# A burst of 60 dense TensorE products at the start of an 8-core transformer block kernel

## The chip, the cores and the metric

The kernel runs on the 8 cores of one Trainium2 chip. The chip has two dies: cores 0 to 3 and cores 4 to 7. All cores run the same program on different inputs, and no core waits for another. Each core has the engines PE (TensorE, products), DVE (VectorE), ACT (ScalarE), POOL (GpSimd) and SP, whose queue issues nearly all DMAs. The metric is the time on the device in microseconds of the slowest core, as the median of several runs.

## The reference

It is one layer of a diffusion transformer with two token mixers, in float32. 1024 latent tokens and 256 context tokens have 1024 features each.

```python
def reference(x, c, ctx, c_ctx, ada_w, ada_b, norm_g, w_in, b_gate, w_pool, pool_scale, q_norm_g, w_qb,
              kv_norm_g, w_kvb, w_proj_pool, w_proj_mla, w_out, final_g):
    ...
        shift, scale, gate = ada_params(c, ada_w[l], ada_b[l])      # silu(c) @ ada_w + ada_b, in three parts
        shift_c, scale_c, gate_c = ada_params(c_ctx, ada_w[l], ada_b[l])
        hx = rms_norm(x, norm_g[l]) * (1.0 + scale[:, None]) + shift[:, None]
        hc = rms_norm(ctx, norm_g[l]) * (1.0 + scale_c) + shift_c
        ux, gpx, qax, kvax, gmx, mpx, mmx = split_in(hx @ w_in[l])
        uc, gpc, qac, kvac, gmc, mpc, mmc = split_in(hc @ w_in[l])
        ...
        attn_x = block_attention(qn_x, qr_x, ...)                   # 16 heads, latents attend to all 1280 keys
        pool_x = pool_mix(ux, w_pool[l], pool_scale[l])
        ...
        x = x + gate[:, None] * merge_branches(pool_x, gpx, attn_x, gmx, mpx, mmx, b_gate[l],
                                               w_proj_pool[l], w_proj_mla[l], w_out[l])
    return rms_norm(x, final_g)
```

## The kernel before

Each core computes the output of its own 128 latent tokens. It needs the latent keys and values of all 1280 tokens, which it computes itself. The work is written out by hand, engine by engine, with semaphores between the engines; each engine runs its list in the order in which it is written.

**The stream.** The weights come in pieces of 128 x 2048 float32 (1 MB), in the order of `PIECES`, into five buffers `wraw`. The first pieces are `scale` 0 to 3 and the first two token tiles (`x` 0); the next is `shift` 0, and it goes into the buffer of `scale` 0 as soon as PE has used that. SP issues them with `piece`, after the constants `vt` and `ident`. For the products in fp32r (one pass instead of several) most pieces are split in a high part `whi`, which ACT makes (`high`), and a low part `wlo`, which POOL or DVE makes (`low_part`).

**The start.** PE first multiplies ones by ones `WARM_UP` times, 128 x 128, into a bank of PSUM that nobody reads. Each such product shows as two passes in the trace. Then it waits for the constants and computes the modulation, `ada(0)` to `ada(3)`, from the four `scale` pieces: 16 passes of 256 columns each, and in the next one a small turning of the rows that ACT copied out (`turn_rows`). DVE scales the key/value weights by it, ACT makes the high part `wx` and DVE the low part. PE turns the tokens (`turn_tokens`), ACT and DVE split them into `xTH` and `xTL`, and the first projection (`latents_of(0)`) needs those and `wx`.

**The front.** Up to about 140 us follow the other token tiles, the context weights, the `shift` part of the modulation, the own tokens' projections for the pooling mixer and the queries. Products, copies and splits of PE, ACT, DVE and POOL take turns there.

**The heads.** From about 140 to 340 us there are 16 steps, one for each attention head. In a step PE computes the scores (`scores`), DVE their maximum (`maximum`, out `nmax`), ACT the exponent into `E`, PE turns and applies them, and PE works on one or two units of the gate and output projections (`STEP_UNITS`), which fill the time. After the last head come the last projections and the final norm.

The names that the change touches: `E` (exponents, first written by the head steps), `zTH` and `zTL` (turned head outputs, first written in the head steps), `psT[1]` (a PSUM bank for turned tiles, first used by `turn_tokens`), and the heads of the lists of SP (L604, L605), DVE (L936 on) and PE (L1408 on).

Of the kernel before, what the change touches and what calls it, by code (L numbers as in the profile page):

```python
# [28 lines left out]
P = 128  # L29
# [8 lines left out]
BANK = 512  # L38
# [34 lines left out]
PW = 2048  # L73
NR = 5
NH = 4
WARM_UP = 14
XB = 4


# [182 lines left out]
def build_program(nc, k):  # L262
    with ExitStack() as ctx:
        def sb(name, shape, dt=F32, place=ctx):
            return place.enter_context(nc.sbuf_tensor(name, shape, dt))

        def sem(name):
            return ctx.enter_context(nc.semaphore(name))
# [96 lines left out]
        E = sb("E", [P, KEYS])  # L365
# [14 lines left out]
        zTH = sb("zTH", [P, HG, P], F32R)  # L380
        zTL = sb("zTL", [P, HG, P], F32R)
# [13 lines left out]
        psT = [ctx.enter_context(nc.psum_tensor(f"psT{b}", [P, BANK], F32)) for b in range(2)]  # L395
# [17 lines left out]
        lo_pool = sem("lo_pool")  # L413
        half_ps = sem("half_ps")
        eps_rdy = sem("eps_rdy")
        ones_rdy = sem("ones_rdy")
        act_step = sem("act_step")
        dve_step = sem("dve_step")
# [71 lines left out]
        def raw(p):  # L490
            return wraw[:, AT[p] % NR, :]
# [13 lines left out]
        def wait_used(eng, p):  # L505

            kind, j = p
            if kind in ("scale", "shift"):
                eng.wait_ge(rows_ps, j + 1 + 4 * (kind == "shift"))
            elif kind == "qn":  # L510
                eng.wait_ge(t_ps, T_AT["qn", 2 * j + 1] + 1)
            elif kind == "kb":
                eng.wait_ge(l_ps, L_END)
            elif p in HALF_AT:
                eng.wait_ge(half_ps, HALF_AT[p] + 1)
            elif kind == "wo":
                eng.wait_ge(r_ps, j - 1)
            else:
                last = {"qr": 1, "mix": 1}.get(kind, j if kind in ("u", "qa", "pm") else j // 2)
                eng.wait_ge(w_ps, W_AT[kind, last] + 1)  # L520
# [57 lines left out]
        @block.sync  # L578
        def _(sp):
            def piece(p):  # L580
                i = AT[p]
                if i >= NR:
                    kind, j = old = PIECES[i - NR]
                    if kind == "x":
                        sp.wait_ge(t_ps, 4 * (j + 1))
                        sp.wait_ge(ssq_rdy, 2 * (j + 1) + (j > 0))
                        if j == 0:
                            sp.wait_ge(xr_rdy, 1)
                    elif kind == "gate":
                        sp.wait_ge(gate_used, 2 * (j + 1))  # L590
                    else:
                        wait_used(sp, old)
                source = k.xk[p[1]] if p[0] == "x" else k.stream[STREAM_AT[p]]
                sp.dma_start(raw(p), source).then_inc(raw_in[i % NR], 16)

            def row_of(r):
                n = ROW_AT[r]
                if n == 0:
                    sp.wait_ge(hTL_rdy, 1)
                if n >= 2:  # L600
                    sp.wait_ge(w_free, W_AT[ROWS[n - 2]] + 1)
                sp.dma_start(row[:, n % 2, :], k.rows[n:n + 1, :].to_broadcast([P, BANK])).then_inc(row_in[n % 2], 16)

            sp.dma_start(vt[:], k.vt).then_inc(const_in, 16)  # L604
            sp.dma_start(ident[:], k.ident).then_inc(const_in, 16)  # L605
            for p in PIECES:
                if p == ("scale", 2):
                    sp.dma_start(wkv[:], k.wkv).then_inc(kv_in, 16)
                if p == ("x", 2):
                    sp.dma_start(xh[0:HALO_ROWS, :], k.xh).then_inc(halo_in, 16)  # L610
                if p == ("qr", 0):
                    sp.dma_start(kcs[:], k.kcs).then_inc(tab_in, 16)
                    sp.dma_start(cinv[:], k.cinv).then_inc(tab_in, 16)
                if p == ("gm", 2):
                    sp.wait_ge(l_ps, L_END)
                    sp.dma_start(wv[:], k.wv).then_inc(wv_in, 16)
                if p == ("mix", 0):
                    row_of(("mix", 0))
                    row_of(("mix", 1))
                if p[0] in ("mp", "mm") and p[1] % 2 == 0:  # L620
                    row_of((p[0], p[1] // 2))
                if p == ("gate", 3):
                    wait_used(sp, ("pp", 3))
                    sp.dma_start(gate[:], k.gate_b.to_broadcast([P, D])).then_inc(gate_in, 16)
                piece(p)
            sp.wait_ge(pv_ps, PAIRS)
            sp.dma_start(xo[:], k.xk[0][:, 0:D]).then_inc(end_in, 16)
            sp.dma_start(fg[:], k.final_g.to_broadcast([P, D])).then_inc(end_in, 16)
            for c, half_rdy in enumerate((out0_rdy, out1_rdy)):
                sp.wait_ge(half_rdy, 1)  # L630
                cc = slice(c * BANK, (c + 1) * BANK)
                sp.dma_start(k.out[:, cc], resg[:, cc]).then_inc(out_done, 16)
            sp.wait_ge(out_done, 32)
# [291 lines left out]
        def _(dve):  # L925
# [3 lines left out]
            def sub_hi(out, x, h):  # L929
                return tt(out, x, h.bitcast(F32), ALU.subtract)  # L930
# [12 lines left out]
                ).then_inc(cond_rdy, 1)  # L943
            dve.wait_ge(cond4H_rdy, 1)
            sub_hi(cond4[:, :, 2:4], cond[:], cond4[:, :, 0:2]).then_inc(cond4_rdy, 1)

            def turned_x(n):
                dve.wait_ge(t_hi, n + 1)
                sub_hi(xTL[:, n % XB, :], psT[n % 2][:], xTH[:, n % XB, :]).then_inc(t_free, 1)
# [394 lines left out]
        def _(pe):  # L1344
            mm = nc.tensor.matmul
# [60 lines left out]
            pe.wait_ge(ones_rdy, 1)  # L1406
            for _ in range(WARM_UP):
                mm(psT[1][:, 0:P], ones[:].to_broadcast([P, P]), ones[:].to_broadcast([P, P]), start=True, stop=True)  # L1408
            pe.wait_ge(const_in, 32)
            for m in range(4):  # L1410
                ada(m)
# [82 lines left out]
            p = ("qa", 0)  # L1494
# [37 lines left out]
            for n in range(HEADS // 4):  # L1532
                p = ("qn", n // 2)
                wait_raw(pe, p)
                ps = t_bank(T_AT["qn", n])
                for i in range(4):
                    for kt in range(QLT):
                        c = kt * D + (4 * (n % 2) + i) * NOPE
                        last = mm(ps[:, i * P:(i + 1) * P], raw(p)[:, c:c + NOPE], qnT[:, kt, :], start=(kt == 0),
                                  stop=(kt == QLT - 1))  # L1540
# [6 lines left out]
            p = ("qr", 0)  # L1547
            wait_raw(pe, p)
            for c in range(2):
                ps = w_bank(("qr", c))  # L1550
                for kt in range(QLT):
                    last = mm(ps[:], qnT[:, kt, :], raw(p)[:, kt * D + c * BANK:kt * D + (c + 1) * BANK],
                              start=(kt == 0), stop=(kt == QLT - 1))
# [13 lines left out]
            p = ("kb", 0)  # L1567
            wait_raw(pe, p)
            for n in range(HEADS // 4):
                ps = l_bank(L_Q + n)  # L1570
                pe.wait_ge(t_free, T_AT["qn", n] + 1)
                for i in range(4):
                    h = 4 * n + i
                    last = mm(ps[:, i * P:(i + 1) * P], raw(p)[:, h * KVL:(h + 1) * KVL], qnope[:, h, :], start=True,
                              stop=True)
# [164 lines left out]
            for a in range(2):  # L1740

                pe.wait_ge(w_free, W_AT["yT", a] + 1)
                for c in range(2):
                    p = ("wo", 2 * a + c)
# [139 lines left out]
```

## Time and profile before

| what | us |
|---|---|
| median of 3 runs | 379.51 (379.23 to 380.44) |
| profiled execution, slowest core (core 4) | 395.5 |
| profiled execution, fastest core | 384.7 |
| PE busy / DVE busy / ACT busy (core 4) | 358.1 / 247.6 / 200.9 |

The profiled execution is one run with the hardware profiler on, and its time is that from the first to the last instruction of a core; the median comes from runs without it. A matmul's end is modelled, so PE's busy time says that it had work, not that it ran at its peak. The granted clock is the share of TensorE's full 2.4 GHz: 0.50 is 1.2 GHz, and values between come from a stretch at another share or from a mean over two stretches. Where an instruction belongs to a helper, its line is that of the helper: L930 is DVE's subtraction for a low part, L667 ACT's copy.

### The profile page before, as it was taken

How to read it: one execution, taken by the hardware profiler on the slowest of the kernel's cores; microseconds unless marked ns; L12 is line 12 of the kernel's file. 1: busy time of each engine (PE TensorE's matmuls, PEld its weight loads, DVE VectorE, ACT ScalarE, POOL GpSimd, SP SyncE). 2: the span in 40 equal slices, each digit the busy share in tenths (PEclk: the TensorE clock that was granted, in tenths of full speed). 3: DMA queues.
4: the chain of work that ended last, by engine and by line, in shares of the span. 5: the costliest groups of instructions: out<-in, count | busy, mean ns of one | idle time of the engine just before them, and what ended most of it. 6: DMA issues, size and time to landing. Idle time of an engine off the chain costs nothing.

```text
span 395.5 us, 4947 instructions; the slowest of 8 cores (384.7 to 395.5 us)
## 1 busy us (share of the span) xinstructions
PE 358.1 (91%) x1948; PEld 300.1 (76%) x1948; DVE 247.6 (63%) x336; ACT 200.9 (51%) x274; POOL 140.2 (35%) x37
## 2 busy tenths in 40 slices
PE   5995969789799999999999999999999979879593
PEld 5345968677796788888989889889898869657483
DVE  0047688984898663575363455654629598683975
ACT  3035658553336682834653664565643654636152
POOL 0004346362530653504412440443224463228700
PEclk9797888999978878888888888889999999889799
DMA  7997456652082907985285157353660849544701
GB/s 180 311 334 246 159 214 214 238 215 108 3 301 80 306 3 236 295 256 184 94 239 197 30 201 239 106 196 123 212 240 22 290 176 303 191 165 119 305 2 53
DMA packets 11767, 73.03 MB, mean 185 GB/s; under 512 B 1568, under 2 KB 1696, under 8 KB 3552
## 3 DMA queue, kind: packets, MB, share of 16 engines
q1 hardware_dynamic: 11600, 72.18, 53.8%
q0 software_dynamic: 144, 0.52, 0.4%
q8 instruction: 16, 0.26, 0.3%
q14 instruction: 7, 0.06, 0.1%
HBM read 72.18 MB, written 0.52 MB: 184 GB/s over the span
## 4 chain that ended last, share of the span: by engine, by line
PE 62%; DVE 22%; issue 5%; DMA 5%; ACT 4%; POOL 0%; ACTq 0%; DVEq 0%; POOLq 0%
PE psW L257 8%; PE psW L259 8%; PE psW L258 8%; PE psT L1348 5%; DMA wraw<-in_stream 5%; PE psO L258 2%; PE psO L257 2%; PE psO L259 2%; PE psW L1424 2%; PE psS L1598 2%; PE psS L1601 2%; PE psS L1600 2%; PE psS L1602 2%; DVE wlo L572 2%; PE psS L1599 2%
## 5 line engine op out<-in xcount | busy, mean ns | idle before, releaser
L572 POOL TENSOR_TENSOR wlo<-wraw,whi 128x2048 fp32r<-128x2048 f32 x28 | 132.0, 4719 | 206.0 <-ACT whi L667 206.0
L667 ACT ACTIVATE whi<-wraw 128x2048 fp32r<-128x2048 f32 x45 | 85.5, 1908 | 13.0 <-DMA wraw<-in_stream 12.1
L572 DVE TENSOR_TENSOR wlo<-wraw,whi 128x2048 fp32r<-128x2048 f32 x17 | 44.4, 2616 | 19.1 <-ACT whi L667 19.0
L930 DVE TENSOR_TENSOR ptL<-psT,ptH 128x512 fp32r<-128x512 f32 (+1 forms) x48 | 27.2, 594 | 25.7 <-ACT ptH L667 25.7
L257 PE MATMUL psW<-whi,hTH 128*128 128x512 f32 (+1 forms) x88 | 37.6, 427 | 4.7 <-DVE gate L1251 2.4
L667 ACT ACTIVATE ptH<-psT 128x512 fp32r<-128x512 f32 (+1 forms) x48 | 23.7, 525 | 31.7 <-PE psT L1348 31.5
L259 PE MATMUL psW<-whi,hTL 128*128 128x512 f32 (+1 forms) x88 | 36.0, 409 | 0.0
L258 PE MATMUL psW<-wlo,hTH 128*128 128x512 f32 (+1 forms) x88 | 36.0, 409 | 0.0
L1179 DVE TENSOR_REDUCE nmax<-psS 128x1 f32<-128x1280 f32 x16 | 23.8, 1489 | 17.8 <-PE psS L1602 17.8
L1424 PE MATMUL psW<-wx,xTH 128*128 128x384 f32 x64 | 23.2, 420 | 7.6 <-DVE wx L930 4.2
L1348 PE MATMUL psT<-ident,E 128*128 128x128 f32 x160 | 24.9, 291 | 3.2 <-DVE ptL L930 3.2
L826 ACT ACTIVATE E<-psS,nmax 128x1280 f32<-128x1280 f32 x16 | 21.3, 1330 | 12.8 <-DVE nmax L1179 12.7
L257 PEld LDWEIGHTS psW<-whi,hTH 128*128 128x128 f32 x88 | 18.3, 208 | 8.7 <-issue 2.9
L1348 PEld LDWEIGHTS psT<-ident,E 128*128 128x128 f32 x160 | 19.8, 148 | 5.6 <-issue 4.3
L258 PE MATMUL psO<-ptL,ctokH 128*128 128x256 f32 x80 | 23.4, 293 | 0.0
L257 PE MATMUL psO<-ptH,ctokH 128*128 128x256 f32 x80 | 23.4, 292 | 0.0
L259 PE MATMUL psO<-ptH,ctokL 128*128 128x256 f32 x80 | 23.3, 292 | 0.0
L259 PEld LDWEIGHTS psW<-whi,hTL 128*128 128x128 f32 x88 | 18.3, 208 | 3.6
L1424 PEld LDWEIGHTS psW<-wx,xTH 128*128 128x128 f32 x64 | 14.3, 223 | 8.4 <-DVE wx L930 4.4
L258 PEld LDWEIGHTS psW<-wlo,hTH 128*128 128x128 f32 x88 | 18.3, 208 | 2.8
L1399 PE MATMUL psS<-wraw,cond 128*2 128x256 f32 x64 | 17.2, 431 | 3.2 <-issue 3.2
L1598 PE MATMUL psS<-cTH,qtH 128*128 128x512 f32 (+1 forms) x48 | 19.7, 409 | 0.0
(250 smaller groups left out, 835.7 us busy)
## 6 DMA issues: line engine op xcount, KB each, us to landing
wraw<-in_stream SPq DMA_DIRECT2D x58, 1024.0 KB, 6.4
wraw<-in_xk SPq DMA_DIRECT2D x5, 1024.0 KB, 13.0
row<-in_rows SPq DMA_DIRECT2D x6, 256.0 KB, 7.8
wv<-in_wv SPq DMA_DIRECT2D x1, 1024.0 KB, 10.9
wkv<-in_wkv SPq DMA_DIRECT2D x1, 768.0 KB, 12.7
win<-in_win POOLq DMA_DIRECT2D x1, 512.0 KB, 6.6
gate<-in_gate_b SPq DMA_DIRECT2D x1, 512.0 KB, 12.1
xo<-in_xk SPq DMA_DIRECT2D x1, 512.0 KB, 5.6
```

The source lines that it names most:

```text
L257: nc.tensor.matmul(out, ah, bh, start=first, stop=False)
L258: nc.tensor.matmul(out, ah, bl, start=False, stop=False)
L259: return nc.tensor.matmul(out, al, bh, start=False, stop=last)
L572: return engine.tensor_tensor(lo(p), raw(p), hi(p).bitcast(F32), ALU.subtract)
L667: return nc.scalar.activation(out, x, ACT.Copy, scale=scale)
L826: nc.scalar.activation(E[:], psS[:, 0:KEYS], ACT.Exp, bias=nmax[:, h:h + 1], accum_out=sums[:, h:h + 1]).then_inc(e_rdy, 1)
L930: return tt(out, x, h.bitcast(F32), ALU.subtract)
L1179: nc.vector.tensor_reduce(nmax[:, h:h + 1], psS[:, 0:KEYS], AX_X, ALU.max, negate=True).then_inc(nmax_rdy, 1)
L1348: return nc.tensor.transpose(out, x, ident[:])
L1399: last = mm(ps[0:2, 0:GD], cond[:, kt, :], raw(p)[:, w], start=(kt == 0), stop=(kt == KT - 1))
L1424: mm(ps[:, 0:2 * KVW], xTH[:, b, f], w[:, kt].rearrange("p a n -> p (a n)"), start=(kt == 0), stop=False)
L1598: mm(out, qtH[:, h, :], cTH[:, c], start=True, stop=False)
```

## The change

PE does 10 warm-up products instead of 14. SP fetches 640 columns of the first token tile into `E`, third in its queue. DVE copies 512 of them into `zTH` and 128 into `zTL`, in fp32r, when they have landed, and PE then multiplies the one by the other 60 times, each time into all 512 columns of `psT[1]`. Nobody reads the result. Then it goes on with the constants' wait and `ada(0)` as before.

```diff
--- before.py
+++ after.py
@@ -73,7 +73,8 @@
 PW = 2048
 NR = 5
 NH = 4
-WARM_UP = 14
+WARM_UP = 10
+BURST = 60
 XB = 4
 
 
@@ -413,6 +414,8 @@
         lo_pool = sem("lo_pool")
         half_ps = sem("half_ps")
         eps_rdy = sem("eps_rdy")
+        burst_in = sem("burst_in")
+        burst_rdy = sem("burst_rdy")
         ones_rdy = sem("ones_rdy")
         act_step = sem("act_step")
         dve_step = sem("dve_step")
@@ -603,6 +606,7 @@
 
             sp.dma_start(vt[:], k.vt).then_inc(const_in, 16)
             sp.dma_start(ident[:], k.ident).then_inc(const_in, 16)
+            sp.dma_start(E[:, 0:BANK + P], k.xk[0][:, 0:BANK + P]).then_inc(burst_in, 16)
             for p in PIECES:
                 if p == ("scale", 2):
                     sp.dma_start(wkv[:], k.wkv).then_inc(kv_in, 16)
@@ -944,6 +948,10 @@
             dve.wait_ge(cond4H_rdy, 1)
             sub_hi(cond4[:, :, 2:4], cond[:], cond4[:, :, 0:2]).then_inc(cond4_rdy, 1)
 
+            dve.wait_ge(burst_in, 16)
+            nc.vector.tensor_copy(zTH[:].rearrange("p a n -> p (a n)"), E[:, 0:BANK])
+            nc.vector.tensor_copy(zTL[:, 0, :], E[:, BANK:BANK + P]).then_inc(burst_rdy, 1)
+
             def turned_x(n):
                 dve.wait_ge(t_hi, n + 1)
                 sub_hi(xTL[:, n % XB, :], psT[n % 2][:], xTH[:, n % XB, :]).then_inc(t_free, 1)
@@ -1406,6 +1414,9 @@
             pe.wait_ge(ones_rdy, 1)
             for _ in range(WARM_UP):
                 mm(psT[1][:, 0:P], ones[:].to_broadcast([P, P]), ones[:].to_broadcast([P, P]), start=True, stop=True)
+            pe.wait_ge(burst_rdy, 1)
+            for _ in range(BURST):
+                mm(psT[1][:], zTL[:, 0, :], zTH[:].rearrange("p a n -> p (a n)"), start=True, stop=True)
             pe.wait_ge(const_in, 32)
             for m in range(4):
                 ada(m)
```

The head of PE's list in the kernel before. `psT<-ones` is the warm-up, `psS<-wraw,cond` the products of `ada`, two passes each, `ident,ada_row` the small turnings:

```order
L1408 MATMUL psT<-ones 128x128 x14
L1399 MATMUL psS<-wraw,cond 2x256 x10
L1378 MATMUL psO<-ident,ada_row 128x2 x2
L1399 MATMUL psS<-wraw,cond 2x256 x8
L1378 MATMUL psW<-ident,ada_row 128x2 x2
L1399 MATMUL psS<-wraw,cond 2x256 x8
```

And in the changed kernel:

```order
L1416 MATMUL psT<-ones 128x128 x10
L1419 MATMUL psT<-zTH,zTL 128x512 x60
L1407 MATMUL psS<-wraw,cond 2x256 x10
L1386 MATMUL psO<-ident,ada_row 128x2 x2
L1407 MATMUL psS<-wraw,cond 2x256 x8
L1386 MATMUL psW<-ident,ada_row 128x2 x2
L1407 MATMUL psS<-wraw,cond 2x256 x8
```

The 60 products stand between the warm-up and the first `ada`; everything behind is in the old order.

The head of SP's queue before (`in_stream` are weight pieces, `in_xk` tokens):

```order
L604 DMA vt<-in_vt 128x43
L605 DMA ident<-in_ident 128x128
L594 DMA wraw<-in_stream 128x2048 x2
L608 DMA wkv<-in_wkv 128x1536
L594 DMA wraw<-in_stream 128x2048 x2
L594 DMA wraw<-in_xk 128x2048
```

And in the changed kernel:

```order
L607 DMA vt<-in_vt 128x43
L608 DMA ident<-in_ident 128x128
L609 DMA E<-in_xk 128x640
L597 DMA wraw<-in_stream 128x2048 x2
L612 DMA wkv<-in_wkv 128x1536
L597 DMA wraw<-in_stream 128x2048 x2
L597 DMA wraw<-in_xk 128x2048
```

One transfer of 128 x 640 has come in ahead of the stream.

The head of DVE's list in the changed kernel; before, the row of `mod_scale` follows the last row of `cond` directly:

```order
L943 TENSOR_SCALAR kgh<-vt 128x1
L945 SCALAR_TENSOR_TENSOR cond<-th_c,vt 128x2x8
L934 TENSOR_TENSOR cond<-cond 128x8x2
L952 CAST zTH<-E 128x512
L953 CAST zTL<-E 128x128
L972 SCALAR_TENSOR_TENSOR mod_scale<-psO,vt 128x4
```

The two copies stand behind the last step of `cond` and ahead of the first step that waits for PE's modulation.

## Rows read from the trace of the kernel before

**Rows 1.** The page's header and granted-clock line (40 slices, slowest core, core 4).

```profile
span 395.5 us, 4947 instructions; the slowest of 8 cores (384.7 to 395.5 us)
...
PEclk9797888999978878888888888889999999889799
```

**Rows 2.** Timeline, core 4: start us, us, engine, line, operation, out<-in, count, [idle before].

```profile
0.90 5.16 PE L1408 MATMUL psT<-ones 128*128 128x128 f32 x28 [0.90 <-POOL ones L641]
...
4.28 0.22 ACT L714 ACTIVATE th_c<-vt 128x16 f32<-128x16 f32 x1 [2.26 <-DMA ident<-in_ident]
...
4.99 0.18 DVE L930 TENSOR_TENSOR cond<-cond 128x16 fp32r<-128x16 f32 x1 [0.28 <-ACT cond L667]
...
9.24 7.25 PE L1399 MATMUL psS<-wraw,cond 128*2 128x256 f32 x20 [3.18 <-issue]
...
16.63 3.62 PE L1399 MATMUL psS<-wraw,cond 128*2 128x256 f32 x16
...
26.82 1.09 PE L1348 MATMUL psT<-ident,wraw 128*128 128x128 f32 x8
...
28.22 1.29 DVE L930 TENSOR_TENSOR xTL<-psT,xTH 128x512 fp32r<-128x512 f32 x2
...
31.51 4.57 DVE L930 TENSOR_TENSOR wx<-wg,wx 128x384 fp32r<-128x384 f32 x1 [1.14 <-ACT wx L667]
```

**Rows 3.** The chain that ended last, core 4: start us, us, what.

```profile
15.65 13.47 DMA wraw<-in_stream
29.15 1.91 ACT whi L667
```

**Rows 4.** Windows, core 4: stretch, busy by engine, granted clock, DMA share, GB/s.

```profile
5.00:6.00 1.00, 1.00 (x10) 0.86 (x8) 0.17 (x1) 1.00 (x1) 0.00 (x0) 1.00 0.64 213
...
8.00:9.00 1.00, 0.00 (x0) 0.00 (x0) 0.00 (x0) 0.00 (x0) 0.00 (x0) 0.52 0.90 295
14.00:15.00 1.00, 1.00 (x4) 0.27 (x3) 0.00 (x0) 0.00 (x0) 0.00 (x0) 0.56 1.12 360
```

**Rows 5.** Timeline of PE, core 0 (first row) and core 5.

```profile
9.28 6.16 PE L1399 MATMUL psS<-wraw,cond 128*2 128x256 f32 x20 [2.25 <-issue]
...
8.74 4.48 PE L1399 MATMUL psS<-wraw,cond 128*2 128x256 f32 x20 [2.85 <-issue]
```

**Rows 6.** Timeline of PE, core 4: products of 512 columns at full clock.

```profile
333.41 0.39 PE L1599 MATMUL psS<-cTL,qtH 128*128 128x512 f32 x1
...
334.79 0.39 PE L1600 MATMUL psS<-cTH,qtL 128*128 128x512 f32 x1
```

**Rows 7.** The chain, core 4: first and last of 67 PE pieces.

```profile
87.30 0.36 PE psW L257
...
99.40 0.33 PE psS L1471
```

**Rows 8.** Windows of core 0 (first two rows) and core 4 (last three).

```profile
106.00:143.00 37.00, 31.79 (x207) 25.75 (x206) 32.03 (x52) 22.41 (x35) 12.25 (x5) 1.00 0.53 185
...
266.00:304.00 38.00, 38.00 (x195) 33.64 (x194) 19.42 (x27) 19.80 (x26) 13.74 (x3) 0.81 0.38 132
...
114.00:141.00 27.00, 26.17 (x143) 20.42 (x142) 21.66 (x41) 15.95 (x30) 9.36 (x3) 0.81 0.58 190
145.00:264.00 119.00, 118.93 (x597) 104.61 (x597) 61.85 (x72) 63.91 (x73) 45.13 (x10) 0.81 0.56 181
266.00:304.00 38.00, 38.00 (x232) 33.73 (x230) 21.35 (x29) 19.92 (x27) 13.81 (x3) 1.00 0.45 161
```

**Rows 9.** Timeline of DVE, maximum of a head's scores: core 0 (first two), core 4.

```profile
255.75 1.49 DVE L1179 TENSOR_REDUCE nmax<-psS 128x1 f32<-128x1280 f32 x1 [1.90 <-PE psS L1602]
...
297.57 1.49 DVE L1179 TENSOR_REDUCE nmax<-psS 128x1 f32<-128x1280 f32 x1 [1.82 <-PE psS L1602]
...
259.92 1.49 DVE L1179 TENSOR_REDUCE nmax<-psS 128x1 f32<-128x1280 f32 x1 [1.91 <-PE psS L1602]
...
297.13 1.49 DVE L1179 TENSOR_REDUCE nmax<-psS 128x1 f32<-128x1280 f32 x1 [1.25 <-PE psS L1602]
```

## The prediction, made before the changed kernel was run

> **What bounds the kernel now.** I read the page's header and clock line first, then the first 37 us of the slowest core in the timeline and in the chain of waits, then the windows of two cores side by side for the granted TensorE clock.
>
> The header and the clock line [rows 1] give a span of 395.5 us on core 4, with the others from 384.7 us, and a granted clock that is not full for long. Sixteen slices of 9.9 us in a row, from the 12th to the 27th, show a 7 or an 8. The windows say what this is: on core 4 the clock is 0.81 in 114 to 141 and 145 to 264 us and full again in 266 to 304 us; core 0 still has 1.00 in 106 to 143 us and still 0.81 in 266 to 304 us [rows 8]. So each core has one stretch of about 160 us at 0.81, and it lies over the densest part of the program, where PE is busy for 38.00 of 38 us at either clock. This stretch I call the hold.
>
> What it costs is read from the head steps, since cores 0 and 4 go through the same ones at different clocks. The maximum of a head's scores starts at 255.75 and, four heads later, at 297.57 us on core 0: 41.8 us at 0.81. On core 4 the same four steps take from 259.92 to 297.13 us, 37.2 us, of which the first 5 are at 0.81 too [rows 8, 9]. So 36.7 us of held time cost 4.6 us: **0.125 us per held us** in the dense part. If all time there were TensorE's, it would be 0.19; other engines take the rest. All 160 us of hold are worth about 20 us.
>
> The start is the other place. PE does 28 passes of the 14 warm-up products in 5.16 us, then stands from 6.05 us until the first 1 MB piece is there, and begins the first 16 passes on it at 9.24 us. The second 16 begin at 16.63 us, the turning of the first tokens at 26.82 us, and DVE starts the low part of the weights `wx`, on which the first projection waits, at 31.51 us [rows 2]. The chain goes another way there: through the 13.47 us of a stream piece (`shift` 0) that was issued when the first 16 passes had freed its buffer at 15.65 us, and ACT's 1.91 us on it [rows 3]. But PE is next to it: ACT had waited for that DMA for less than 0.5 us. The first 16 passes ran at half clock: the granted clock falls in 8 to 9 us, after PE had stood, and is 0.56 in 14 to 15 us [rows 4]. Cores differ in this. Core 0 stood 2.25 us and has 6.16 us for its first 20 passes, core 5 stood 2.85 us and has 4.48 us [rows 5].
>
> **The change, part by part.** *Four warm-up products less.* That is 8 passes of 28. At 5.16 us / 28 = 0.184 us each [rows 2], or 0.219 on core 0, whose 28 passes ended 2.25 us before 9.28 us [rows 5], PE is through with 20 passes at 0.9 + 3.7 to 4.4 = 4.6 to 5.3 us. Nothing waits for that; worth nothing by itself.
>
> *The new DMA.* It moves 128 x 640 x 4 bytes = 0.33 MB and stands third on SP's queue, ahead of the whole stream. The constants are there at 4.28 us [rows 2]; at the 213 GB/s of the next microsecond [rows 4] it needs 1.5 us more, so 5.9 us is the lower bound. The upper bound is the first piece's arrival, about 9.2 us. I take 6.3 us, near the lower end, because it is issued ahead of that piece. It pushes the stream back by 0.33 MB, 1.1 us at the 295 GB/s of 8 to 9 us [rows 4]; that is hidden, since PE now wants the first piece much later.
>
> *The two DVE copies.* DVE is idle from 5.17 us. The nearest row for 512 columns is 1.29 us for two subtractions from PSUM [rows 2], 0.65 each; two copies of 512 and 128 columns then cost 0.4 to 0.8 us, and I take 0.75. The burst can start at 7.1 us (bounds 6.3 and 10).
>
> *The 60 products.* Each has 512 columns in one pass, with a weight load beside it. Of such products of the scores at full clock, one starts at 333.41 and the sixth after it at 334.79 us [rows 6]: 0.23 us each. 60 of them take **13.8 us** at full clock. At 0.81 it is 0.284 each, 17.0 us. PE stands about 2 us before them and the shortened warm-up leaves less work ahead; core 0 found half clock after a gap of 2.25 us, core 5 none after 2.85 us [rows 5]. The stretch of half clock cost core 0 6.16 - 4.48 = 1.7 us on those 20 passes. I take 0.6, a third of that. The burst ends at 7.1 + 13.8 + 0.6 = **21.5 us** (bounds 20 and 27).
>
> *What is late then.* Everything behind it on PE. Four sets of 16 passes at 3.62 us and three small turnings of 0.21 us are 15.1 us at full clock [rows 2], so the token turning starts at 36.6 us. From there to DVE's `wx` it was 31.51 - 26.82 = 4.7 us, less 0.45 us that ACT stood for the DMA: 4.2 us. So `wx` starts at 40.8 us instead of 31.51: **+9.3 us**. The half clock that the first 16 passes no longer meet, 2.8 us on core 4, is already inside this. The `shift` 0 piece, now issued at 21.5 + 3.6 = 25.1 us, is wanted at 38.4 us, 13.3 us later; it took 13.47 us behind a full queue and will have an emptier one, because five buffers are full by then. Behind `wx` the chain runs through ACT, DVE and PE, whose order is unchanged; no transfer there gives the time back. The other cores start `wx` within 1.4 us of core 4 and shift alike.
>
> *The hold.* Nothing in the code sets it. If it comes where it came, it adds nothing: it lasts as long and covers the same kind of work.
>
> The sum is +9 us: 395.5 + 9 = 404.5 us for a profiled slowest core, and 379.5 + 9 = **388.5 us** for the median of the runs, which lies 16 us under this profile's slowest core and 5 us under its fastest. The delay is at the start, so it adds to both alike.
>
> **The rivals.** *The burst brings the hold forward.* For it: the operands are real token values, dense, and all cores run them, and dense work on such values is what stands where the hold comes now. If the hold then lies from about 20 to 180 us, it covers a front where PE is not the limit for much of the time. The three remaining sets of 16 passes cost 11.3 x 0.23 = 2.6 us more; the PE pieces of the chain at full clock from 40 to 105 us, mostly the 67 from 87.30 to 99.7 us [rows 7], some 15.5 us in all, cost 3.6 us. Core 0 also pays for 105 to 143 us, about 3 us. In exchange core 0 is free from 180 us, which is its old 161 us, to 305: 144 x 0.125 = 18 us. Core 0: 9.3 + 9.2 - 18 = 0. Core 4 was held until 265 us and gains less: 100 x 0.125 = 12.5, so 9.3 + 6.2 - 12.5 = +3. The slowest core decides: about **382.5 us**, with 377 to 386 by how far the burst's cost and the 0.125 are off.
>
> *Faster.* The same mechanism decides this one at its edge. If the burst costs 7 us, as it does when it starts warm at 6.3 us, and a held microsecond is worth 0.15, core 0 gets 7 + 9.2 - 21.6 = -5 and core 4 gets 7 + 6.2 - 15 = -2: **377.5 us**. It is faster from the point at which 100 us less of hold in core 4's head steps are worth more than the burst and the front together. Against it: both must be at their ends, and the hold must move on all cores.
>
> *Two holds.* If the hold comes early and a second follows once the dense part is reached, nothing is gained back and the last dense stretch is held too: 9 + 6 to 9 + about 5 = +21, **400 us**. Against it: core 4 ran 38 us at full clock with PE at 38.00 of 38 directly after its hold [rows 8] and was not held again.
>
> The Trainium skill (TensorE: Matmul & The Clock Gate, Seeing it yourself) describes a peak-current limiter that takes a whole die to 13/16 once three of its cores run dense matmuls on random data, which ones do not trip, and that holds while the load lasts. The 0.81 agrees with 13/16. That it lasts as long as the load does not agree: core 4's load in 266 to 304 us was as dense as before [rows 8]. By that rule the burst trips it and the dense part trips it again, which is the rival of two holds.
>
> *The change does not do what it says.* The products could be too few or too early to move the clock. Then it is the forecast.
>
> **How the numbers follow.** A hold in its old place has a chance of 0.45 (386 to 392 us). What speaks for it is that a chain of dense products at full clock runs from 87 us on [rows 7] before the hold comes (slice 12 of the clock line on core 4, after 143 us on core 0), so a burst of 13.8 us may be too short. The early hold has 0.32 in all: 0.12 faster, 0.07 near the old time, 0.13 slower. Two holds have 0.20 (396 to 404 us), and 0.03 goes to a gain that I can't name. The likeliest time is 388.5 us. The range is 379.5 to 402 us: below it lie the faster cases, above it a part of two holds. About 0.3% (1.1 us) is what a measurement of this kernel can tell from no change: faster 0.15, same 0.08, slower 0.77.
>
> **What would show it.** In the changed kernel's timeline: 20 passes of warm-up, a gap until about 7 us, 60 products of 512 columns 0.23 us apart (0.28 if held), a last one near 21 us, the first 16 passes right behind in 3.6 us with no wait, and `wx` on DVE near 41 us. In the windows: whether 0.81 appears before 40 us, where it ends, and whether it comes back. The maximum of the first head tells the loss so far, the last head's what the clock gave back. The forecast is wrong if the first maximum is under 5 us later, or if the hold has moved.

## The result and the profile after

The changed kernel takes 393.97 us in the median of 5 runs (392.36 to 397.91), the kernel before 379.51 us (378.93 to 386.13, 5 runs). The medians differ by 14.5 us (3.8%); the ratio is 1.0437, with a 95% interval of 1.0368 to 1.0505. Runs that the hardware disturbed are left out of ratios; on two of the chips used below that is most runs of every kernel, and there I compare single cores.

The profiled execution of the changed kernel has a span of 391.7 us on its slowest core, and it was not the execution before with something added: every core ran at a higher mean clock (0.934 to 0.968). The page of core 6:

```profile
span 391.7 us, 5054 instructions; the slowest of 8 cores (376.6 to 391.7 us)
...
PEclk8789969699989999989999999998989999999699
```

The sixteen slices of 7 and 8 of [rows 1] are gone. The timeline of the start, core 6, answers to [rows 2]:

```profile
0.90 4.15 PE L1416 MATMUL psT<-ones 128*128 128x128 f32 x20 [0.90 <-POOL ones L645]
...
8.40 0.43 DVE L952 CAST zTH<-E 128x512 fp32r<-128x512 f32 x1 [2.72 <-DMA E<-in_xk]
8.75 0.22 DVE L953 CAST zTL<-E 128x128 fp32r<-128x128 f32 x1
...
9.02 17.35 PE L1419 MATMUL psT<-zTH,zTL 128*128 128x512 f32 x60 [3.97 <-DVE zTL L953]
...
26.30 5.09 PE L1407 MATMUL psS<-wraw,cond 128*2 128x256 f32 x20
...
41.73 1.09 PE L1356 MATMUL psT<-ident,wraw 128*128 128x128 f32 x8
...
45.87 4.54 DVE L934 TENSOR_TENSOR wx<-wg,wx 128x384 fp32r<-128x384 f32 x1 [0.59 <-ACT wx L671]
```

The low part of `wx` starts at 45.87 us; in [rows 2] it was 31.51. That is 14.4 us, about as much as the medians differ by. The cores did not shift alike, though. Before, all eight started this `wx` between 29.86 and 31.72 us; now core 0 starts it at 38.73 and core 3 at 47.80, and the mean goes from 30.9 to 44.2 us. The chain of waits (start us, us, what) shows what the start now consists of; the DMA piece that led it in [rows 3] is no longer there:

```profile
1.66 6.72 DMA E<-in_xk
...
8.40 0.43 DVE zTH L952
8.83 0.15 DVE zTL L953
...
9.02 17.35 PE psT L1419 x60
26.37 5.02 PE psS L1407 x20
```

Three things are longer than in the forecast: the transfer landed near 8.4 us and not at 6.3, the 60 products took 17.35 us and not 14.4, and the first 20 passes behind them 5.02 us and not 4.5. The windows of core 6 say why (stretch, busy by engine, granted clock, DMA share, GB/s), and answer to [rows 8]:

```profile
9.00:14.00 5.00, 4.98 (x12) 3.92 (x13) 0.00 (x0) 0.00 (x0) 0.00 (x0) 0.50 0.99 317
9.00:19.00 10.00, 9.98 (x32) 8.02 (x33) 0.00 (x0) 0.00 (x0) 0.00 (x0) 0.72 1.01 341
20.50:29.50 9.00, 9.00 (x36) 5.72 (x35) 0.00 (x0) 0.00 (x0) 0.00 (x0) 0.81 0.35 124
```

The burst began at half clock (0.50 in 9 to 14 us), after 3.97 us in which PE stood, and was brought to 0.81 at its end. On core 0 of the same execution neither happened:

```profile
0.89 3.98 PE L1416 MATMUL psT<-ones 128*128 128x128 f32 x20 [0.89 <-POOL ones L645]
5.95 13.90 PE L1419 MATMUL psT<-zTH,zTL 128*128 128x512 f32 x60 [1.07 <-DVE zTL L953]
```

There the transfer took 3.5 us from issue to landing, and the burst began 3 us sooner. Core 0 was done at 376.6 us, core 6 at 391.7; the slowest core makes the time.

### The profile page after: what moved, and what is told of

Same layout as the page of the kernel before. It is cut to its first block, busy times and chain, and to the rows that moved or that the text cites. A ratio compares the mean times of both kernels' runs of the same rounds, so it can differ in the third digit from the quotient of the medians.

```text
span 391.7 us, 5054 instructions; the slowest of 8 cores (376.6 to 391.7 us)
## 1 busy us (share of the span) xinstructions
PE 352.9 (90%) x2000; PEld 295.6 (75%) x2000; DVE 244.9 (63%) x338; ACT 200.6 (51%) x274; POOL 142.8 (36%) x37
## 4 chain that ended last, share of the span: by engine, by line
PE 62%; DVE 23%; ACT 5%; issue 4%; DMA 4%; POOL 0%; SPq 0%; ACTq 0%; DVEq 0%
PE psW L258 7%; PE psW L259 7%; PE psW L260 6%; PE psT L1356 5%; PE psT L1419 4%; PE psS L1407 4%; PE psO L259 2%; PE psO L258 2%; PE psO L260 2%; DVE wlo L575 2%; PE psW L1435 2%; PE psS L1609 2%; DVE gacc L1272 2%; PE psS L1612 2%; PE psS L1613 2%
## 5 line engine op out<-in xcount | busy, mean ns | idle before, releaser
L575 POOL TENSOR_TENSOR wlo<-wraw,whi 128x2048 fp32r<-128x2048 f32 x28 | 134.6, 4810 | 200.1 <-ACT whi L671 200.1
L671 ACT ACTIVATE whi<-wraw 128x2048 fp32r<-128x2048 f32 x45 | 85.8, 1911 | 12.5 <-DMA wraw<-in_stream 11.5
L575 DVE TENSOR_TENSOR wlo<-wraw,whi 128x2048 fp32r<-128x2048 f32 x17 | 42.3, 2494 | 20.8 <-ACT whi L671 20.8
L258 PE MATMUL psW<-whi,hTH 128*128 128x512 f32 (+1 forms) x88 | 35.8, 407 | 2.9 <-DVE hTL L934 1.1
L260 PE MATMUL psW<-whi,hTL 128*128 128x512 f32 (+1 forms) x88 | 34.4, 391 | 0.0
L259 PE MATMUL psW<-wlo,hTH 128*128 128x512 f32 (+1 forms) x88 | 34.3, 390 | 0.0
L830 ACT ACTIVATE E<-psS,nmax 128x1280 f32<-128x1280 f32 x16 | 21.3, 1332 | 12.5 <-DVE nmax L1187 12.5
L1356 PE MATMUL psT<-ident,E 128*128 128x128 f32 x160 | 23.2, 277 | 3.8 <-DVE ptL L934 3.8
L258 PEld LDWEIGHTS psW<-whi,hTH 128*128 128x128 f32 x88 | 17.1, 194 | 6.9 <-issue 2.6
L1419 PE MATMUL psT<-zTH,zTL 128*128 128x512 f32 x60 | 17.3, 460 | 4.0 <-DVE zTL L953 4.0
L671 ACT ACTIVATE ada_row<-psS 2x256 f32<-2x256 f32 (+1 forms) x8 | 3.0, 369 | 33.2 <-PE psS L1407 32.9
L1419 PEld LDWEIGHTS psT<-zTH,zTL 128*128 128x128 f32 x60 | 13.8, 231 | 7.3 <-DVE zTL L953 4.2
```

The lines of the kernel that those rows point to most:

```text
L258: nc.tensor.matmul(out, ah, bh, start=first, stop=False)
L259: nc.tensor.matmul(out, ah, bl, start=False, stop=False)
L260: return nc.tensor.matmul(out, al, bh, start=False, stop=last)
L575: return engine.tensor_tensor(lo(p), raw(p), hi(p).bitcast(F32), ALU.subtract)
L671: return nc.scalar.activation(out, x, ACT.Copy, scale=scale)
L830: nc.scalar.activation(E[:], psS[:, 0:KEYS], ACT.Exp, bias=nmax[:, h:h + 1], accum_out=sums[:, h:h + 1]).then_inc(e_rdy, 1)
```

## The experiments

In the names of the runs, e is for experiment. "First maximum" is the start of DVE's maximum for head 0; what happened until then is the start and the front. The means of spans are over cores with a mean granted clock over 0.94 where nothing else is said, which leaves out cores with the long stretch at 0.81. In the first set they are over all cores. The error is that of the mean; it takes the cores as independent, and since the two cores of a pair can lie 7 us apart (375.8 and 368.8 in e6_warm22), it is rather too small.

### First set: where the clock and the loss are

**e0_before**, the kernel before, unchanged.

> The kernel before, unchanged, run on the same chip as the changed one so that the granted clocks can be compared. Theory A (the long stretch at 0.81 in the profiled execution of before belongs to that execution, not to the kernel): here the stretch of 160 us is missing or much shorter, and the profiled slowest core is near 381 us. Rival B (the burst takes the long stretch away and costs more than 14 us elsewhere): the stretch of about 160 us is there again and the profiled slowest core is near 395 us while the median stays at 380 us.

Measured: 388.43 us in the median (ratio to the other runs of before 0.9988, interval 0.9938 to 1.0037), slowest profiled core 382.7 us. No core has the stretch of 160 us. On this chip 0.81 comes in short pieces instead, with full clock between. Windows of core 0:

```profile
125.00:146.00 21.00, 19.88 (x131) 16.62 (x130) 14.60 (x24) 16.71 (x26) 10.21 (x3) 1.00 0.56 176
147.00:161.00 14.00, 14.00 (x71) 12.09 (x70) 6.47 (x8) 6.77 (x6) 5.36 (x2) 0.81 0.93 288
181.00:205.00 24.00, 23.60 (x140) 20.62 (x139) 14.55 (x18) 14.60 (x19) 8.76 (x2) 1.00 0.52 183
```

So the long stretch of [rows 8] is not a part of every execution of the kernel. Theory A holds, and 395.5 us was no picture of the 379.5 us runs.

**e1_after**, the changed kernel, unchanged.

> The changed kernel, unchanged, beside the kernel before. Both theories: about 394 us, ratio 1.035 to 1.05. Burst start 6 to 10 us, first maximum of a head's scores at 149 to 158 us on all cores; 0.81 only in short stretches.

Measured: 401.87 us, ratio 1.0367 (1.0267 to 1.0468), +13.4 us. The mean span of all cores is 393.8 +- 0.9 us against 381.6 +- 0.3. Here the burst does bring 0.81, on every core, and it buys nothing in the heads. Core 0:

```profile
6.00:16.00 10.00, 9.97 (x44) 8.27 (x45) 0.00 (x0) 0.78 (x2) 0.00 (x0) 1.00 0.97 300
17.00:31.00 14.00, 14.00 (x57) 6.35 (x56) 1.72 (x7) 1.16 (x3) 0.00 (x0) 0.81 0.76 252
...
159.00:173.00 14.00, 13.99 (x66) 11.81 (x65) 7.40 (x9) 9.09 (x10) 7.18 (x2) 0.81 0.93 291
193.00:206.00 13.00, 13.00 (x82) 11.58 (x82) 6.64 (x10) 7.56 (x10) 4.61 (x1) 1.00 0.39 139
```

The first maximum is at 153.19 us on core 0 here and at 143.24 us in e0_before; on core 4 at 158.64 and 141.53:

```profile
153.19 1.49 DVE L1187 TENSOR_REDUCE nmax<-psS 128x1 f32<-128x1280 f32 x1
```

```profile
143.24 1.48 DVE L1179 TENSOR_REDUCE nmax<-psS 128x1 f32<-128x1280 f32 x1
```

In the mean of the 8 profiled cores the first maximum is 14.4 us later (155.8 against 141.4) and the span 14.7 us longer (394.6 against 379.9). From `wx` to the first maximum it is 111.1 us against 111.0, and from the first maximum to the last 187.4 against 187.1. Nothing behind the burst gave anything back or cost more.

**e2_burst0**, only the 60 products taken out.

```diff
-BURST = 60
+BURST = 0
```

> The changed kernel with BURST = 0: 10 warm-up products, the transfer, the two DVE copies and PE's wait for them stay, the 60 products go. Theory: the products are nearly all of the cost, so 380 to 382 us (ratio 1.000 to 1.008; the transfer delays the first weight piece by 1 us). Rival (the late transfer and the wait make up a third): 384 us or more.

Measured: 390.51 us, ratio 1.0058 (1.0013 to 1.0103), mean span 383.7 +- 0.4: +2.1 us by either. The transfer costs more than the 1 us that I gave it: the first weight piece comes later and PE stands longer with fewer warm-up products behind it, so the first 20 passes take 5.8 to 7.1 us on all cores, where e0_before has 4.5 to 6.2; they begin at 9.9 to 12.5 us, and there at 8.0 to 9.3. The run does not separate the transfer from the four warm-up products that are missing. Core 0:

```profile
9.95 6.21 PE L1407 MATMUL psS<-wraw,cond 128*2 128x256 f32 x20 [4.42 <-DMA wraw<-in_stream]
```

**e3_zeros**, the same burst on zeros (the result is not touched by it).

```diff
-            nc.vector.tensor_copy(zTH[:].rearrange("p a n -> p (a n)"), E[:, 0:BANK])
-            nc.vector.tensor_copy(zTL[:, 0, :], E[:, BANK:BANK + P]).then_inc(burst_rdy, 1)
+            ts(zTH[:].rearrange("p a n -> p (a n)"), E[:, 0:BANK], 0.0, None, ALU.mult)
+            ts(zTL[:, 0, :], E[:, BANK:BANK + P], 0.0, None, ALU.mult).then_inc(burst_rdy, 1)
```

> The changed kernel with the two copies multiplied by zero, so that the 60 products have the same shape, place and count but zero operands; the output is not touched by them. Theory (the cost is the time that the products take, plus some 3 us because real values bring the clock to 0.81 inside the burst): no 0.81 before 40 us, the burst takes 13.8 us where it starts warm, 389 to 391 us. Rival (the data do not matter): the same 0.81 stretch in the burst and 394 us.

Measured: 399.98 us, ratio 1.0294 (1.0171 to 1.0417), +11.5 us; mean span 392.4 +- 0.8. No core has 0.81 before 150 us. Core 1, whose burst starts within 0.05 us of the same core's in e1_after, takes 15.29 us, where it took 16.71 on real values; the window below shows full clock, and e1_after's has 0.81:

```profile
8.54 15.29 PE L1419 MATMUL psT<-zTH,zTL 128*128 128x512 f32 x60 [3.32 <-DVE zTL L953]
```

```profile
12.00:24.00 12.00, 12.00 (x55) 9.57 (x54) 0.00 (x0) 0.00 (x0) 0.00 (x0) 1.00 0.95 325
```

```profile
17.00:31.00 14.00, 14.00 (x56) 8.59 (x55) 0.16 (x1) 0.37 (x1) 0.00 (x0) 0.81 0.54 184
```

The values that nobody reads do cost clock on this chip, 1.4 us of burst. In the whole time the two kernels' intervals overlap, so the 1.9 us between them is not shown there.

### Second set: length, arrival, and better places

These four ran on a chip on which the long stretch comes to pairs of cores in most runs, also of the kernel before (8 of 11; its median is 392.17 us, its lowest 378.02). Medians say little there. Undisturbed cores of before have a mean of 373.2 +- 0.5 us.

**e4_burst30**, 30 products instead of 60 (`BURST = 30`).

> The changed kernel with BURST = 30. Theory (each product on the path costs 0.23 to 0.28 us, beside a fixed part for the transfer and the gap): with 60 it was +13.4 us and with 0 it was +2.1 us, so +7 to +8 us here, ratio 1.018 to 1.021. Rival (a burst long enough brings 0.81 and only that costs): 30 products are too few for it and it is +3 us or less.

Measured: undisturbed cores 377.3 +- 0.8, +4.1 +- 0.9 us, the lowest run 387.25. That is less than the theory's 7 to 8, a miss, and not clear of the rival's 3. The rival's reason fails, since there is no 0.81 in the burst here. The first maximum of the six undisturbed profiled cores is at 148.3 us in the mean, 6.9 us behind e0_before's 141.4, which is the theory's size but a comparison across two chips.

**e5_nodma**, 60 products on values that are in SBUF already.

```diff
-            sp.dma_start(E[:, 0:BANK + P], k.xk[0][:, 0:BANK + P]).then_inc(burst_in, 16)
...
-            dve.wait_ge(burst_in, 16)
-            nc.vector.tensor_copy(zTH[:].rearrange("p a n -> p (a n)"), E[:, 0:BANK])
-            nc.vector.tensor_copy(zTL[:, 0, :], E[:, BANK:BANK + P]).then_inc(burst_rdy, 1)
+            nc.vector.tensor_copy(zTH[:], vt[:, 0:HG].unsqueeze(2).to_broadcast([P, HG, P]))
+            nc.vector.tensor_copy(zTL[:, 0, :], ident[:]).then_inc(burst_rdy, 1)
```

> The changed kernel with 60 products whose operands are copied from the constants vt and ident instead of a token tile, so the transfer goes and the burst may start as soon as the constants are there. Theory (the burst starts 2 to 3.5 us earlier on most cores, at 5.5 to 6 us, and takes 13.8 us; the late transfer was a part of the loss of its own): +9 to +10 us, ratio 1.023 to 1.026. Rival (the arrival of the operands does not matter, since the first weight piece would be late as well): +13 us.

Measured: undisturbed cores 381.2 +- 0.8, +8.0 +- 0.9 us. Every core starts its burst between 5.4 and 6.2 us and takes 13.9 us, but for two of 14.4 and 15.6. Core 0:

```profile
5.83 13.90 PE L1417 MATMUL psT<-zTH,zTL 128*128 128x512 f32 x60 [1.01 <-DVE zTL L951]
```

This is near what I had priced, 9 us, without the late arrival, the half clock behind it and 0.81. The mean first maximum is at 150.0 us; in e10_after below, with the transfer and without 0.81 as well, it is at 154.3. One of the two operands is `ident`, nearly all zeros, so that 0.81 is absent here says nothing on dense values.

**e6_warm22** and **e7_fill**, built on the kernel before: 22 warm-up products, and with e7 also 16 dense products where PE stands for `wx`.

```diff
-WARM_UP = 14
+WARM_UP = 22
+FILL = 16
...
+                    if t == 0 and kt == 3 * QKT:
+                        for _ in range(FILL):
+                            mm(s_bank(0), xTH[:, 0, 0:P], xTH[:, 0, :], start=True, stop=True)
```

> The kernel before with WARM_UP = 22 instead of 14, no burst: 16 more passes of 0.11 to 0.21 us fill the gap in which PE stands for the first weight piece. Theory: the first 16 passes of ada then run at full clock on all cores (3.6 us instead of up to 6.4), and 0 to 2 us are gained at the first maximum: ratio 0.995 to 1.000. Rival (the stream's 1 MB piece of shift is the bound behind it, so nothing moves): ratio 1.000 and the same first maximum.

> The same as the kernel with 22 warm-up products, and 16 dense products of 512 columns on token values that nobody reads, put where PE stands some 5 us for the low part of wx in the first projection. Theory (dense products cost nothing where PE stands anyway, and they keep the clock up behind it): the half clock from 33 to 40 us goes, 2 to 3 us less at the first maximum, ratio 0.990 to 0.996 to the kernel before. Rival (they run over the wait's end and delay the projection): 1.000 or more.

Measured: undisturbed cores 372.7 +- 0.6 and 372.5 +- 0.9, against 373.2 +- 0.5. With 22 warm-up products the first 20 passes take 4.5 us on all cores of e6, as expected, but the low part of `wx` starts no sooner (31.1 us in the mean, 30.4 in e0_before). The half clock behind the gap went with e7 on all eight cores. Core 7 of e6_warm22 and of e7_fill, which differ by the filler alone:

```profile
34.00:40.00 6.00, 4.52 (x19) 4.52 (x20) 4.08 (x6) 1.46 (x4) 1.01 (x1) 0.50 0.57 232
```

```profile
34.00:40.00 6.00, 5.54 (x40) 4.86 (x39) 5.08 (x9) 1.36 (x4) 0.89 (x1) 1.00 0.48 184
```

Neither gain in time is clear of the scatter (e7's ratio is 1.0153, interval 0.9970 to 1.0337). Both inconclusive.

### Third set: is anything bought, and the filler alone

A third chip, of the same habit: before has a median of 394.2 us, its lowest is 377.97, undisturbed cores 373.8 +- 0.5.

**e8_burst240**, `BURST = 240`, and **e10_after**, the changed kernel again.

> The changed kernel with BURST = 240, four times as many products on real token values. Rival of the early hold (dense work on real values uses up a stretch of 0.81 early, so that the head steps later have the clock to themselves): 0.81 covers most of the burst, and in the head steps there is less 0.81 than in the changed kernel beside it. Theory (the clock of the heads follows the heads' own work, nothing is bought): as much 0.81 in the heads as with 60, every head step as long as with 60, and the whole loss is the burst's own length, 180 more products of 0.23 to 0.284 us, +41 to +51 us over the kernel with 60.

> The changed kernel again, for the comparison with the longer burst and the filler on one chip. Both theories: +12 to +15 us on the kernel before, first maximum 12 to 14 us later than there.

Measured: undisturbed cores 424.8 +- 1.2 and 383.7 +- 0.9 us. From 60 to 240 products that is 41.1 us for 180, 0.228 us each, which is the price at full clock. Core 0 of e8_burst240, the burst and two windows:

```profile
9.42 57.52 PE L1419 MATMUL psT<-zTH,zTL 128*128 128x512 f32 x240 [3.98 <-DVE zTL L953]
```

```profile
16.00:90.00 74.00, 69.84 (x325) 51.12 (x323) 10.31 (x18) 9.10 (x17) 4.53 (x1) 1.00 0.31 104
180.00:400.00 220.00, 211.38 (x1224) 181.25 (x1222) 140.08 (x167) 131.16 (x159) 98.00 (x22) 1.00 0.61 204
```

No core of the two profiled executions has any 0.81, neither in a burst of 57 us on real values nor behind it. The rival's first step, that the burst brings 0.81, fails on this chip. The 9.9 +- 1.0 us of loss (383.7 - 373.8) are what the change costs without it, less than the 12 to 15 that I expected for e10_after. The head steps from the first to the last maximum take 177.5 us with 240 products and 178.4 with 60: the long burst bought nothing there. Core 4 of e10_after has the half clock at the start of its burst and nothing else, and answers to the 13.90 us of core 0 in the result:

```profile
10.01 16.51 PE L1419 MATMUL psT<-zTH,zTL 128*128 128x512 f32 x60 [4.50 <-DVE zTL L953]
```

That start at half clock costs 2.6 us. The median of e10_after was 396.81 us, ratio 1.0218 (1.0022 to 1.0415); that of e8_burst240 441.92. In the second execution of e8_burst240 cores 0 to 3 had a mean clock of 0.90, as cores with the long stretch have, so a long burst does not seem to use it up either; that execution has no kept trace.

**e9_fill14** and **e11_fill14b**, the kernel before with only the 16 dense products (14 warm-up products as before), on the third chip and on a fourth.

> The kernel before (14 warm-up products, no burst) with the 16 dense products only where PE stands for the low part of wx in the first projection. Theory: the half clock from 33 to 40 us goes, 1 to 2 us gained, mean span of undisturbed cores 1 to 2 us under before, ratio 0.995 to 0.999. Rival (what is gained there is waited for later, at DVE's chain of 50 to 85 us): first maximum and ratio as before.

> The kernel with 14 warm-up products and 16 dense products in the first projection's gap, again, beside the kernel before. Theory: on cores that have no long stretch at 0.81 (mean clock over 0.945) the mean span is 1 to 3 us under that of the kernel before, as it was 371.6 against 373.7 us; whether the median of the slowest core moves depends on how often the long stretch comes, which this kernel does not lower. Rival: the 2 us were scatter between cores, and the means agree within 0.7 us.

Measured, e9_fill14: undisturbed cores 371.6 +- 0.8 against 373.8 +- 0.5, but the long stretch was in each of the 7 runs, and the ratio is 1.0364 (1.0201 to 1.0527). e11_fill14b ran where the long stretch is rare: **377.55 us against 379.43, ratio 0.9926 (0.9889 to 0.9964)**; mean span 370.9 +- 0.3 against 373.1 +- 0.3 (96 and 127 cores). The products fill the gap, and on six of the eight profiled cores the clock stays up behind it; on cores 0 and 4 it falls to half between 37 and 41 us all the same. How much of the 2 us the clock brings is not measured. Core 7 of e11_fill14b:

```profile
33.28 3.86 PE L1424 MATMUL psS<-xTH 128*128 128x512 f32 x16
```

```profile
34.00:40.00 6.00, 5.97 (x35) 4.89 (x33) 5.16 (x5) 2.94 (x7) 2.69 (x1) 1.00 0.37 152
```

The gap itself has a cause that no run here touches. DVE's subtraction for `wx`, 128 x 384, takes 0.56 us the third time and 4.57 us the fourth [rows 2], and meanwhile POOL runs a low part of its own. Core 4 of the kernel before:

```profile
27.75 0.56 DVE L930 TENSOR_TENSOR wx<-wg,wx 128x384 fp32r<-128x384 f32 x1 [2.34 <-ACT wx L667]
...
31.14 4.51 POOL L572 TENSOR_TENSOR wlo<-wraw,whi 128x2048 fp32r<-128x2048 f32 x1 [30.30 <-ACT whi L667]
```

That the one holds up the other is likely from these times and not shown, and whether parting them is worth more than filling the gap is not tested.

The version with the filler is 0.7% faster than the kernel before where the long stretch is rare. On the third chip it was not shown to be faster; the ratio of 1.0364 there sets runs with the long stretch against runs of before that have none, and so does e7's. Whether the filler makes the long stretch likelier stays open: it was in 13 of 13 runs of e7_fill and e9_fill14 and in 16 of 22 of before on the same two chips, and in the execution below it begins within the filler on two cores.

**An early long stretch, by chance.** In the profiled execution of e9_fill14 three kinds of cores stand side by side. Cores 4 and 5 have the long stretch from 34 us, in the filler, until 194 us; cores 2 and 3 from 130 until 289 us; cores 0, 1, 6 and 7 have none. First core 4, then core 2:

```profile
34.00:55.00 21.00, 18.09 (x117) 16.41 (x116) 16.22 (x26) 13.02 (x25) 9.55 (x4) 0.81 0.65 227
...
195.00:340.00 145.00, 140.17 (x811) 121.64 (x810) 94.13 (x112) 84.12 (x102) 58.38 (x13) 1.00 0.59 193
```

```profile
150.00:285.00 135.00, 134.93 (x674) 118.43 (x673) 70.10 (x82) 70.09 (x80) 46.34 (x11) 0.81 0.51 182
```

Mean spans: 370.1 us with none, 381.4 with the early one, 390.3 with the late one. The late stretch costs 20 us, the early one 11.

## Why the prediction was right and where it was not

**Direction and place: right.** The loss is at the start. The first maximum is 14.4 us later in e1_after, the time 13.4 us longer, and behind `wx` nothing moved (111.1 us to the first maximum against 111.0).

**The size: +9 forecast, +14.5 measured.** The measured 394.0 us lies above the 386 to 392 that the prediction gave for the case that it took as likeliest. That the stated range holds it is luck: the range went up to 402 for the sake of the rival of two holds, which did not happen. The step that missed is the term "the burst ends at 21.5 us". On core 6 it ended at 26.4, and `wx` followed 19.5 us behind it, where I had 19.3. Of the 5 us, 1.9 is the start (9.02 instead of 7.1 us) and 3.0 the length (17.35 instead of 14.4). The step "the other cores shift alike" missed too: the eight cores started `wx` within 1.9 us of each other before and within 9.1 us after, by when the transfer landed and what clock the burst had, and the slowest core makes the time.

*The transfer.* I put its landing at 6.3 us, near the lower bound, because it is issued ahead of the stream. It took 6.72 us from issue to landing with the stream behind it, and on most cores the burst began at 8 to 10 us. The upper bound held; the lower one, 5.9 us, did not, since on core 0 it landed at 5.2. Of the cost of 12.2 us in mean span on the first chip, 2.1 is there without a single product (e2_burst0), and without the transfer 60 products cost 8.0 us (e5_nodma, on the second chip).

*The half clock.* I gave it 0.6 us by a chance of a third; where it comes it costs 2.6 us (e10_after, core 4), so it is most of the 3 us of length. It hangs on the transfer: PE stood 3.0 to 4.8 us on six of the cores, not 2, and with that core 6's burst began at half clock.

*0.81 inside the burst.* I had kept this as a bound (0.284 us per product) and set it at nothing in the forecast. Core 6 had it for 9.5 us from 20 us on, and every core of e1_after had it too. The zeros show that the values bring it: 1.4 us on core 1.

**The price of a product: as forecast.** 0.23 us forecast, 0.228 measured from 60 to 240.

**The hold: a wrong reading with no effect on the sum.** I wrote that each core has one stretch of about 160 us at 0.81. It was a property of that execution. The means to see it were at hand: the profile's slowest core was 16 us over the median and even its fastest 5 us over, while [rows 9] priced the stretch at 20 us. I noted both and did not put them together. The forecast kept the hold in place, so the difference did not suffer; the two rivals built on moving it did. The prediction called itself wrong "if the hold has moved"; that sign could not be read, since there was no hold to move.

**Rival of the early hold (382.5 us, 0.32 with its faster case): did not happen.** None of the profiled executions with a burst shows the long stretch begin in it, not even with 240 products. Its arithmetic was sound: the early stretch that e9_fill14 caught costs 11 us, the late one 20, as the rows of before had given, and the 9 us between them would have paid for less than the burst's 10 to 14.

**Rival of two holds: did not happen.** On the first set's chip 0.81 came in the burst and came again in the heads, as the Trainium skill has it (TensorE: Matmul & The Clock Gate, Seeing it yourself: dense work on random data on three cores of a die brings 13/16 as long as it lasts). But it was there in the heads of the kernel before as well, so the second one was no cost of the change. In the profiled execution of the changed kernel the head steps took 178.8 us in the mean, with short pieces of 0.81 on cores 4 to 7, and 178.4 in e10_after without any. That zeros do not bring it agrees with the Trainium skill: e3_zeros has full clock in 12 to 24 us. That it holds as long as the load does not agree: PE is as busy in the windows at 1.00 as in those at 0.81. That such work brings it does not agree on the third chip, where e8_burst240 had 57 us of dense products on token values on all cores without it.

## What to carry to other kernels

Work ahead of the first real product is free only while the engine would stand anyway; past that each dense 512-column product is 0.23 us on the path, whoever reads it. Dummy products belong into a gap that the trace shows, sized to it and on operands that are already there: the same idea, 16 products in a 4 us gap, gained 0.7% on a chip where the long stretch is rare, while 60 at the head lost 4%. Where the long stretch is common that gain was not shown, and whether the filler invites it is open. And before a stretch of low clock in one profiled execution is made part of an argument, compare that execution's span with the median: it was 16 us longer here, and by e0_before that was the stretch.

## What was not expected of the hardware

The granted clock of 0.81 has habits that differ by chip for the same kernel: none, pieces of 3 to 40 us between which PE is as dense, or one stretch of 159 to 162 us. The long one comes to pairs of cores (0 and 1, 2 and 3, and so on), at times to several pairs at once, and not in every run. Three executions on the first and the fourth chip had a mean clock of 0.83 to 0.88 on all four cores of one die; no trace of these is kept. A burst of 57 us on all eight cores passed without 0.81 on one chip, where 14 us brought 0.81 on another. What starts it is not settled by these runs.

A transfer of 0.33 MB that is issued ahead of a stream of 1 MB transfers took 6.72 us to land on core 6 and 3.5 us on core 0 of the same execution.
